# Reordering VectorE's work at the norms, the output projection and the end of a two-block transformer kernel

**Profile.** How to read it: one execution, slowest core, us unless ns; L and a number is a source line. 1 busy time by engine, 2 the same in 40 slices (tenths; PEclk the granted TensorE clock), 3 DMA queues, 4 the chain that set the end, 5 groups by cost and what they waited for, 6 DMA issues and landing times.

```text
span 1346.1 us, 17337 instructions
## 1 busy us (share of the span) xinstructions
PE 1324.5 (98%) x6741; PEld 1111.5 (83%) x6741; DVE 876.7 (65%) x1210; ACT 697.1 (52%) x1112; POOL 76.1 (6%) x114
## 2 busy tenths in 40 slices
PE   7999999999999999999999999999999999999997
PEld 5788878888888888888877888888888888888885
DVE  6797768777667665665547664676664676766464
ACT  3765564553545553554665553555554544455452
POOL 1401000000002000001001000001000010100000
PEclk9999999999999999999999999999999999999999
DMA  9967744557455655546517556556655564665641
GB/s 350 319 215 242 278 173 162 182 223 253 181 214 190 191 188 192 196 172 222 188 63 221 186 188 214 192 170 220 208 182 178 185 232 175 206 201 187 199 171 69
DMA packets 160222, 268.45 MB, mean 199 GB/s; under 512 B 9755, under 2 KB 103052, under 8 KB 160012
## 3 DMA queue, kind: packets, MB, share of 16 engines
q1 hardware_dynamic: 152428, 239.47, 52.3%
q0 software_dynamic: 7648, 27.85, 5.9%
q10 hardware_dynamic: 64, 0.02, 0.0%
HBM read 266.21 MB, written 1.07 MB: 199 GB/s over the span
## 4 chain that ended last, share of the span: by engine, by line
PE 94%; DVE 2%; DMA 2%; ACT 1%; issue 0%; SPq 0%; POOL 0%; DVEq 0%; ACTq 0%; POOLq 0%
PE TBB L843 12%; PE UPP L843 12%; PE Y L791 10%; PE Y L792 10%; PE Y L793 10%; PE UPP L791 7%; PE UPP L793 7%; PE UPP L792 7%; PE TBB L844 6%; PE UPP L844 6%; PE TBB L888 2%; DMA WADA<-in_w_ada 1%; PE Y L920 1%; DVE ADA L1851 1%; PE Y L927 1%
## 5 line engine op out<-in xcount | busy, mean ns | idle before, releaser
L1730 DVE TENSOR_TENSOR WL<-RAW,WH 128x1024 fp32r<-128x1024 f32 (+1 forms) x434 | 499.2, 1197 | 170.4 <-ACT WH L1313 166.6
L1313 ACT CAST WH<-RAW 128x1024 fp32r<-128x1024 f32 (+1 forms) x434 | 421.6, 1028 | 195.0 <-PE Y L793 70.4
L843 PE MATMUL UPP<-AHL,WH 128*128 128x512 f32 x672 | 240.2, 400 | 0.0
L843 PE MATMUL TBB<-AHL,WH 128*128 128x512 f32 x672 | 238.8, 398 | 0.0
L791 PE MATMUL Y<-WH,HH 128*128 128x512 f32 (+1 forms) x496 | 192.1, 387 | 0.0
L793 PE MATMUL Y<-WH,HL 128*128 128x512 f32 (+1 forms) x496 | 191.4, 386 | 0.0
L792 PE MATMUL Y<-WL,HH 128*128 128x512 f32 (+1 forms) x496 | 191.3, 386 | 0.0
L844 PE MATMUL TBB<-AHL,WL 128*128 128x256 f32 x672 | 188.4, 280 | 0.0
L844 PE MATMUL UPP<-AHL,WL 128*128 128x256 f32 x672 | 188.4, 280 | 0.0
L791 PE MATMUL UPP<-WH,AHL 128*128 128x512 f32 x432 | 176.8, 409 | 1.0 <-DVE AHL L1736 0.5
L793 PE MATMUL UPP<-WH,AHL 128*128 128x512 f32 x432 | 169.0, 391 | 0.0
(11 more groups left out here) (260 smaller groups left out, 1382.9 us busy)
## 6 DMA issues: line engine op xcount, KB each, us to landing
RAW<-in_ffn_w_gu SPq DMA_DIRECT2D x176, 512.0 KB, 4.9
RAW<-in_ffn_w_down SPq DMA_DIRECT2D x80, 512.0 KB, 4.3
RAW<-in_w_mlp SPq DMA_DIRECT2D x64, 512.0 KB, 4.4
RAW<-in_w_in SPq DMA_DIRECT2D x34, 512.0 KB, 6.1
PIECE<-in_w_ada POOLq DMA_DIRECT2D x32, 512.0 KB, 5.9
RAW<-in_a_w_in SPq DMA_DIRECT2D x24, 512.0 KB, 4.8
WADA<-in_w_ada SPq DMA_DIRECT2D x14, 512.0 KB, 9.3
RAW<-in_w_out SPq DMA_DIRECT2D x8, 512.0 KB, 4.3
```

The source lines that it names most:

```text
L843: pe.matmul(banks[:, block, :], WH[:, u % 2, w], AHL[:, k, :], start=k == 0, stop=False)
L1313: act.copy(WH[:, u % 2, q * n:(q + 1) * n], raw_half(u, q // 2)[:, (q % 2) * n:(q % 2 + 1) * n]).then_inc(wh_done, 1)
L1730: ve.tensor_tensor(WL[:, u % 2, o], raw_half(u, q // 2)[:, (q % 2) * n:(q % 2 + 1) * n], WH[:, u % 2, o].bitcast(F32), ALU.subtract).then_ ...
```

**Old kernel.**

| what | value |
|---|---|
| median of 3 runs (lowest to highest) | 1347.61 us (1347.33 to 1348.98) |
| the profiled execution's own time | 1347.83 us |
| its span in the profile | 1346.1 us |
| TensorE matmul busy | 1324.5 us (98%) |
| VectorE busy | 876.7 us (65%) |
| ScalarE busy | 697.1 us (52%) |
| GpSimd busy | 76.1 us (6%) |
| splits into WL (L1730, x434) | 499.2 us, 1197 ns each |
| casts into WH (L1313, x434) | 421.6 us, 1028 ns each |
| granted TensorE clock, mean | 0.998 |

**Task.**

```python
def second_block(x, ...):
    for i in range(2):
        x = layer_norm(ALPHA * x + 0.5 * swiglu(x, ffn_w_gu[i, 0], ffn_w_down[i, 0]), ...)
        y = moba_attention(x, ...) if i == 0 else pool_mixer(x, ...)
        x = layer_norm(ALPHA * x + y, ...)
        x = layer_norm(ALPHA * x + 0.5 * swiglu(x, ffn_w_gu[i, 1], ffn_w_down[i, 1]), ...)
    return x

def layer_norm(x, g, b):
    mu = mean(x); var = mean((x - mu) ** 2)
    return (x - mu) * rsqrt(var + LN_EPS) * g + b
```

**Modification.** In every norm the scaling of token tile 0 is put ahead of the first two splits of the coming unit instead of behind them. At the attention's output projection the cast and the split of the first quarter of its second unit are put ahead of the last transposed rows. In the last block of all, TensorE finishes the first 512 output columns before it begins the other 512, and signals them apart, so that VectorE's first addition waits for the first half alone.

```diff
@@ deep (TensorE)
-                for k in ks:
-                    for h in range(2):
...
+                closing = (u, tok) == (len(UNITS) - 1, 1)
+                steps = [(k, h) for k in ks for h in range(2)]
+                if closing:
+                    steps.sort(key=lambda kh: kh[1])
+                for k, h in steps:
...
+                    if not closing:
                         quarter_taken(mm, u, tok, o + HALF)
+                    elif (k, h) == (kts - 1, 0):
+                        mm.then_inc(half_done, 1)
@@ ScalarE, after the attention
+            round_unit(UNIT[("aout", 1)], (0,))
             for tok in range(TOK):
                 my_high(tok, 1)
-            round_unit(UNIT[("aout", 1)])
+            round_unit(UNIT[("aout", 1)], (1, 2, 3))
@@ norms (VectorE)
                 begin(0)
                 centre(0, rms, gain)
+                scaled(name, 0, rms, dst, offset, signal)
                 split_unit(u, (0, 1))
-                scaled(name, 0, rms, dst, offset, signal)
                 split_unit(u, (2, 3))
@@ layer_norm, begin (VectorE)
-                    ve.wait_ge(mm_done, MM_NO[UNIT[unit], tok])
                     for h in range(2):
+                        if h or turned or tok == 0:
+                            ve.wait_ge(mm_done, MM_NO[UNIT[unit], tok])
+                        else:
+                            ve.wait_ge(half_done, 1)
@@ VectorE, after the attention
+            split_unit(UNIT[("aout", 1)], (0,))
             my_low(1)
-            split_unit(UNIT[("aout", 1)])
+            split_unit(UNIT[("aout", 1)], (1, 2, 3))
```

More of the change, by code:

```diff
@@ L445, in build @@
         out_ready = sem("out_ready")
+        half_done = sem("half_done")
         out_done = sem("out_done")
@@ L860, in deep @@
                     pe.wait_ge(y_free[tok], DEEP[product])
-                for k in ks:
-                    for h in range(2):
[L863 to L869, removed]
+                closing = (u, tok) == (len(UNITS) - 1, 1)
[3 more added lines that the diff above has]
+                for k, h in steps:
+                    if turns and (k, h) == (2, 1):
+                        chain_turns(*turns)
+                    o = k * D + h * HALF
+                    quarters(u, tok, o + HALF)
+                    w = slice(o, o + HALF)
+                    mm = three(dst[h][:, :], ah[:, k0 + k, ts], al[:, k0 + k, ts], WH[:, u % 2, w],
+                               WL[:, u % 2, w], first and k == 0, last and k == kts - 1)
+                    if not closing:
                         quarter_taken(mm, u, tok, o + HALF)
+                    elif (k, h) == (kts - 1, 0):
+                        mm.then_inc(half_done, 1)
                 if ks[-1] == kts - 1:
```

**Predicted.** TensorE, busy for 1324.5 of 1346.1 us, was taken to bound the kernel. The terms -0.8 - 0.3 - 0.6 + 2.7 + 0.6 = +1.6 us gave 1349.2 us, range 1347.0 to 1351.2.

**Outcome.** The kernel needs nearly the same time, 0.45% more.

The changed kernel takes 1353.88 us (median of 4 runs, 1352.92 to 1354.27), against 1347.47 us for the kernel before. The ratio is 1.0045 with a 95% interval of 1.003 to 1.006: about 6 us slower, outside the predicted range. The profiled execution took 1354.27 us and its span is 1352.5 us, 6.4 us longer than the 1346.1 us of before.

The account below looks back on a forecast made before the run.

Parts of the forecast that it names:

- The chain: At the norm behind feed-forward 0: later splits delay the staging buffer's load to 604.1, casts to 609.4, token tile 1's scaling to 615.4.
- the 0.9 us by which the first scaling was to move: At the norm behind feed-forward 0: token tile 0's scaling can run some 0.9 us earlier.
- its own row: Profile reading at the norm behind feed-forward 0: RS ready at 600.66, token tile 0's scaling ran at 601.42.
- the charge of 0.45 us a norm: At six of the seven transposed norms: token tile 1's late scaling stalls TensorE 0.2 to 0.7 us, taken as 0.45, 2.7 in all.
- The gain of 0.8 us for its early scaling: At the attention norm: TensorE's one 0.80 us wait for token tile 0's scaled rows goes.
- 0.6 us for token tile 0's late low parts: At the attention norm: four splits push token tile 0's low parts late, a loss of 0.6 us.
- a share of the 2.7: At the attention norm: 0.45 us of loss, as at each of six transposed norms, for token tile 1's late scaling.
- The first addition under the last matmuls: At the kernel's end: the first 512-column addition runs under the last 12 matmuls, a gain of about 0.6 us.
- The output projection's quarter ahead: At the output projection: TensorE's 0.29 us wait for the first split quarter goes, a gain of 0.3 us.
- The strongest way to the other side: At every norm: weights land early enough that token tile 1's slack holds, only the 1.7 us gains stay, 1345.9 us.

**Why the prediction was wrong.**

The forecast was 1.6 us of loss, 1349.2 us, with 0.74 on a change within 0.2% and 0.23 on a slower kernel; the time rose by 6.4 us to 1353.88 us.

**The main cause.** At each norm the first tile's scaling moved ahead of two weight splits, and these splits free the staging buffer for the next unit's weights. Behind feed-forward 0 the second split ended 2.6 us later, measured from TensorE's arrival, and the transfer, the casts and everything behind them moved with it, until TensorE, which fills 98% of the time, stood still. With the norms' old order put back, and the rest of the change kept, the kernel took 1347.41 us, as the kernel before on the same chip (1347.98). With the half-unit transfers behind the seven norms left out the changed kernel took 1348.40 us (ratio 1.0001), while leaving them out of the kernel before changed nothing (1.0005). In the traces, leaving them out takes 5.1 us from the changed kernel's loss at six of the norms (5.99 to 0.90 us); the attention norm's 2.2 us stay, and come of VectorE's own queue.

**The chain was right, the charge at its end too small.** Behind feed-forward 0 the prediction named the load start, the cast at 609.4 us and the second tile's scaling at 615.4; after taking off the 1.70 us by which TensorE was already late, the casts came at 609.44 and the scaling at 615.46. Only the 0.9 us by which the first scaling was to move exceeded its own row, which allowed 0.76 (ready at 600.66, run at 601.42); it moved by 0.98, since RS itself came 0.3 us sooner.

The step that failed is the charge of 0.45 us a norm, 2.7 us in all, taken from one norm and one reader, the second tile's scaled rows. TensorE waited for these rows at no norm. Before it came to them it waited for the next unit's split weights, which VectorE makes just ahead of that scaling. In the kernel before, these were ready 1.07 us before TensorE used them; a delay of 1.64 us behind feed-forward 0 left a loss of 0.57. So far the size was near, but 0.2 us of smaller losses came on top, 0.77 in all. And it did not carry over to the other norms. Behind feed-forward 1, feed-forward 2 and the pooling mixer the loads started 2.6 us later too, but the split weights came 1.94, 2.89 and 1.83 us later against the same slack. At the five norms so charged, other than the attention norm, the loss was 5.48 us against 2.25 forecast; at the norm behind the MLP, which was charged nothing, it was 0.51 us, and there the split weights had been only 0.32 us early. The time of a transfer was taken as fixed, and it was not: behind feed-forward 2 the casts started 6.55 us after the issue in the changed kernel, and 4.9 us after it in the kernel with the old order at the attention norm alone; that norm lost 2.01 us in the one and 0.43 in the other.

**The attention norm was taken for about even.** The gain of 0.8 us for its early scaling was real: TensorE's wait before the transposes vanished. Against it stood 0.6 us for token tile 0's late low parts, and a share of the 2.7, so that the forecast was a loss of 0.25 us. The low parts came behind four splits instead of two, and TensorE idled 1.89 us. Behind that wait the clock fell in the profiled execution, which cost another 1.6 us that the prediction had no term for, and the norm lost 2.19 us in all. With the transfers left out it still lost 2.16 us, so it is VectorE's queue and not the transfers. With the old order at this norm alone, the loss there shrank to 0.32 us and the granted clock stayed at 1.00; the kernel took 1352.56 us, a gain that is not clear of noise. The median does not seem to rest on those 1.6 us: three of the changed kernel's four executions had a mean clock of 0.998, which leaves hardly any room for that stretch, and were nearly as long. Without them the norms' 8.2 us less the two gains of 1.2 come to 5.4 us, an estimate from one profile, of the 6.4 measured.

**The small gains were right in size.** The first addition under the last matmuls gave 0.61 us (0.6 forecast). The output projection's quarter ahead gave 0.57 us where 0.3 was forecast; with the old norm order, 0.3 us of it went into a longer wait at the next norm. With these two parts alone, 1347.41 us, the time is not distinguishable from the kernel before (0.9987 to 1.0005).

**The strongest way to the other side** was that the weights land early enough for the second tile's slack to hold at every norm. The weights landed late, and TensorE lost time at all seven, though never by waiting for the second tile's scaling itself.

**What stays open.** Some stretches of feed-forward products ran 0.12 us faster in every 6.36 us, 1.05 us in all in feed-forward 1: its matmuls with 512 columns took 396 ns in the mean, against 401 ns before. The changed kernel shows this too with the old norm order and with the transfers left out, but not with the old order at the attention norm alone. No run tells why. The opening's 0.93 us is not explained either; the change does not touch its code. The kernels of the experiments had 0.63 us there (old norm order), 0.52 (old order at the attention norm), -0.20 (transfers left out) and 0.53 (the kernel before without the transfers), and half clock came in the first two of these as in the changed kernel, in one execution each. How much of the 6.4 us is the varying landing of transfers was not measured apart, nor why half clock seems to follow the long wait in some executions and not in others.

**What to carry to other kernels.**

Before a cheap operation is pulled ahead of a split, ask what the split frees: the buffer's next transfer, some 5 us long, starts when the split ends, and the chain behind it ends far from the place of the edit. An engine that idles for a result is best given work that others wait for; filling the wait for RS with two splits was worth more than an earlier scaling. On a TensorE that is 98% busy, count the slack at every later reader (weights, low parts, second tile) and let the smallest one set the charge; a wait of about 2 us can bring slow matmuls behind it as well.

**What the runs showed of the hardware.**

The clock after a wait. After the 1.9 us without a matmul the granted clock was 0.68 over the next 3.9 us (0.61 over 4.4 us in the changed kernel without the transfers), eight matmuls going at 0.43 us instead of 0.23; after the norms' waits of 0.2 to 1.1 us the lag shows no such growth from matmul to matmul. The length of a wait does not decide it alone: three other executions of the changed kernel had a mean clock of 0.998, which leaves hardly any room for such a stretch, and in the opening a wait of 0.9 us (at 18.6 us in the changed kernel, 18.3 us before) was followed by a clock of 0.72 between 20 and 26 us in the one and by 1.00 in the other. The Trainium skill, TensorE: Matmul & The Clock Gate, Part 1, says that "the default state is throttled, and activity releases the throttle"; the trace agrees in that the clock fell behind idle time and came back to 1.00 under matmuls. The trace adds that a stall in the middle of dense work can cost nearly its own length again.

GpSimd beside VectorE. At the norms before and behind the MLP GpSimd's one-column addition for VAR took 2.34 and 2.33 us in the kernel before, while VectorE ran splits, and 0.30 us in the changed one, while VectorE idled. RS came sooner by that, and the scaling with it. The Trainium skill, SBUF — State Buffer, Terms, calls the port pair of these two engines exclusive, with the loser fully blocked; the trace fits, though GpSimd's spans in a profile are rough. VectorE's idle time was thus shorter than the old trace suggests, and the order still lost.
